# Feature-major weight products as two 64-row halves of the TensorE array

### What is the reference?

```python
for i in range(DEPTH):                       # DEPTH = 2
    hn = rms_norm(h, mix_norm_w[i])
    mix = nsa_mixer(hn, ...) if i % 2 == 0 else ssd_mixer(hn, ...)
    h = h + mix
    h = h + swiglu(rms_norm(h, ffn_norm_w[i]), ffn_w_gate[i], ffn_w_up[i], ffn_w_down[i])

def swiglu(h, w_gate, w_up, w_down):         # 1024 -> 2816 -> 1024
    return (jax.nn.silu(h @ w_gate) * (h @ w_up)) @ w_down
```

### What does the change do?

Each block of 128 contraction rows is taken as two halves of 64 array rows. In the first turn over a chunk's blocks, the upper half multiplies into one output tile and the lower half into the other, each in its own PSUM bank; the two halves' matmuls alternate in program order. In the second turn, the halves change tiles, after a wait until both halves' last matmul of the first turn is done. There are twice as many matmuls, each of 64 rows and 512 columns. Both tiles are finished, and their `products` counted, at the end of the second turn, and both `before` waits stand at the start of the chunk. In the residual products, whose tiles gather several chunks, every other chunk begins with the halves the other way round (`flip`).

```diff
--- before.py
+++ after.py
@@ -252,6 +252,7 @@
         hi_done = sem("weights_hi_done")
         lo_done = sem("weights_lo_done")
         products = sem("products_done")
+        halves_done = sem("row_halves_done")
         evac = sem("tiles_evacuated")
         masks_cast, zeroed, sq_done, acc_done, colsum_done, mean_done, rstd_done, diag_done, rbc_done = map(
             sem, ("masks_cast", "square_sum_zeroed", "squares_done", "square_sum_done", "colsum_done",
@@ -354,25 +355,40 @@
 
                 return lambda kt: pe.wait_ge(xl_done, 8 * L + kt + 1)
 
-            def chunk_F(n, i, per, x, ks, banks, first, last, before=None, between=None, each=None):
+            def chunk_F(n, i, per, x, ks, banks, first, last, before=None, between=None, each=None, flip=0):
 
                 pe.wait_ge(lo_done, at(n + 1, i, per))
                 s = n % 2
+                turns = 2 * (n - CHUNK["nsa_out"] - (9 if n > CHUNK["dt"] else 0))
                 for m in range(2):
                     if before:
                         before(m)
-                    o = ps[:, banks[m], :]
+                for turn in range(2):
+                    if turn:
+                        pe.wait_ge(halves_done, at(turns + 2, i, 2 * per))
                     for k, kt in enumerate(ks):
-                        w = slice(k * 256 + m * P, k * 256 + (m + 1) * P)
-                        if each and m == 0:
+                        if each and turn == 0:
                             each(kt)
-                        hi, lo = x(kt)
-                        oo = o if len(hi.shape) == 2 else o.rearrange("p (a b) -> p a b", b=P)
-                        ins = split_product(oo, (wh[:, s, w], wl[:, s, w]), (hi, lo),
-                                            first and k == 0, last and k == len(ks) - 1)
-                    ins.then_inc(products, 1)
+                        tiles = []
+                        for half in ((0, 1), (1, 0))[turn ^ flip]:
+                            m = half ^ turn ^ flip
+                            r = slice(half * 64, (half + 1) * 64)
+                            w = slice(k * 256 + m * P, k * 256 + (m + 1) * P)
+                            o = ps[:, banks[m], :]
+                            hi, lo = x(kt)
+                            if len(hi.shape) == 3:
+                                o = o.rearrange("p (a b) -> p a b", b=P)
+                            tiles.append((o, wh[r, s, w], wl[r, s, w], hi[r], lo[r]))
+                        for o, wa, _, hi, _ in tiles:
+                            mm(o, wa, hi, start=first and turn == k == 0, stop=False)
+                        for o, wa, _, _, lo in tiles:
+                            mm(o, wa, lo, start=False, stop=False)
+                        for o, _, wb, hi, _ in tiles:
+                            ins = mm(o, wb, hi, start=False, stop=last and turn == 1 and k == len(ks) - 1)
+                            if k == len(ks) - 1:
+                                ins.then_inc(products if turn else halves_done, 1)
                     if between:
-                        between(m)
+                        between(turn)
 
             def chunk_T(n, i, per, ks, width, first, last, before=None, each=None, bank=0):
 
@@ -455,7 +471,7 @@
                             if ready and q == 1:
                                 ready()
                             chunk_F(n0 + p * len(ks) + q, i, per, x, range(starts[q], starts[q] + nk),
-                                    (2 * p, 2 * p + 1), q == 0, q == len(ks) - 1, before=free, between=between)
+                                    (2 * p, 2 * p + 1), q == 0, q == len(ks) - 1, before=free, between=between, flip=q % 2)
                 if late:
                     turn(0)
                     turn(1)
```

### What did one profiled run look like?

How to read it: one execution, slowest core, us unless ns; L and a number is a source line. 1 busy time by engine, 2 the same in 40 slices (tenths; PEclk the granted TensorE clock), 3 DMA queues, 4 the chain that set the end, 5 groups by cost and what they waited for, 6 DMA issues and landing times.

```text
span 1636.8 us, 20914 instructions
## 1 busy us (share of the span) xinstructions
PE 1531.7 (94%) x7565; PEld 1234.3 (75%) x7565; DVE 869.6 (53%) x1265; ACT 631.8 (39%) x895; POOL 252.7 (15%) x288
## 2 busy tenths in 40 slices
PE   5989898977999999999999999998799999999999
PEld 4777676756788888788888877676587888887887
DVE  4556757583444444433388766788623544444222
ACT  4435546463344434322323353445122443443111
POOL 4223141300200000000100025666311000000000
PEclk9989989899999999999999999999699999999999
DMA  7200101011222222222222221111022222222222
GB/s 305 77 26 2 52 0 51 0 52 52 77 80 99 103 89 90 103 103 103 103 103 78 102 77 52 53 51 52 1 80 100 77 103 99 81 101 103 103 103 77
DMA packets 19199, 129.47 MB, mean 79 GB/s; under 512 B 2257, under 2 KB 2897, under 8 KB 4561
## 3 DMA queue, kind: packets, MB, share of 16 engines
q1 hardware_dynamic: 19008, 126.75, 21.7%
q10 hardware_dynamic: 144, 2.10, 0.4%
HBM read 126.74 MB, written 2.10 MB: 79 GB/s over the span
## 4 chain that ended last, share of the span: by engine, by line
PE 81%; DVE 6%; issue 6%; POOL 5%; ACT 2%; DVEq 0%; POOLq 0%; ACTq 0%
PE ps L349 22%; PE ps L351 21%; PE ps L350 21%; PE ps L610 3%; PE ps L593 2%; PE ps L758 2%; PE ps L573 2%; POOL Lx L1708 2%; DVE sm L1353 1%; PE ps L538 1%; DVE Pm L1366 1%; PE ps L539 1%; POOL sqacc L1634 1%; PE ps L589 1%; PE ps L730 1%
## 5 line engine op out<-in xcount | busy, mean ns | idle before, releaser
L1136 DVE TENSOR_TENSOR wl<-wraw,wh 128x2048 fp32r<-128x2048 f32 x112 | 264.6, 2362 | 276.5 <-ACT wh L813 276.4
L349 PE MATMUL ps<-xh,wh 128*128 128x512 f32 (+2 forms) x912 | 358.7, 393 | 6.1 <-DVE xl L1146 3.4
L351 PE MATMUL ps<-xh,wl 128*128 128x512 f32 (+2 forms) x912 | 355.9, 390 | 0.0
L350 PE MATMUL ps<-xl,wh 128*128 128x512 f32 (+2 forms) x912 | 355.6, 390 | 0.0
L813 ACT ACTIVATE wh<-wraw 128x2048 fp32r<-128x2048 f32 x112 | 213.9, 1910 | 186.4 <-PE ps L351 176.6
L349 PEld LDWEIGHTS ps<-xh,wh 128*128 128x128 f32 (+2 forms) x912 | 170.5, 187 | 44.3 <-issue 4.5
L350 PEld LDWEIGHTS ps<-xl,wh 128*128 128x128 f32 (+2 forms) x912 | 170.6, 187 | 37.1 <-issue 0.7
L351 PEld LDWEIGHTS ps<-xh,wl 128*128 128x128 f32 (+2 forms) x912 | 170.3, 187 | 37.0
L349 PE MATMUL ps<-hh,wh 128*128 128x512 f32 x352 | 137.7, 391 | 4.1 <-DVE hid L1216 4.1
L351 PE MATMUL ps<-hh,wl 128*128 128x512 f32 x352 | 137.6, 391 | 0.0
L350 PE MATMUL ps<-hl,wh 128*128 128x512 f32 x352 | 137.6, 391 | 0.0
(11 more groups left out here) (257 smaller groups left out, 2575.5 us busy)
## 6 DMA issues: line engine op xcount, KB each, us to landing
wraw<-wstream SPq DMA_DIRECT2D x112, 1024.0 KB, 4.8
cw<-cw_in SPq DMA_DIRECT2D x1, 4096.0 KB, 18.5
xT<-xT_in SPq DMA_DIRECT2D x4, 512.0 KB, 9.0
xT<-xT_in ACTq DMA_DIRECT2D x1, 2048.0 KB, 7.7
out<-xT SPq DMA_DIRECT2D x8, 256.0 KB, 6.2
rows<-rows_in SPq DMA_DIRECT2D x1, 276.0 KB, 11.2
tri<-tri_in SPq DMA_DIRECT2D x1, 192.0 KB, 9.9
cmask<-cmask_in SPq DMA_DIRECT2D x1, 128.0 KB, 10.6
```

What stands on the lines that cost most here:

```text
L349: mm(o, wa[0], xa[0], start=start, stop=False)
L350: mm(o, wa[0], xa[1], start=False, stop=False)
L351: return mm(o, wa[1], xa[0], start=False, stop=stop)
L1136: TTo(wl[:, s, :], wraw[:, s, :], wh[:, s, :].bitcast(F32), ALU.subtract).then_inc(lo_done, 1)
```

### How long did it take before?

| | |
|---|---|
| median of 3 runs | 1629.15 us (1628.17 to 1640.37) |
| profiled execution | 1638.64 us |
| its span in the profile | 1636.8 us |
| mean granted TensorE clock in it | 0.97 of full speed |
| PE (matmul) busy | 1531.7 us, 94% |
| PEld (weight load) busy | 1234.3 us, 75% |
| DVE (VectorE) busy | 869.6 us, 53% |
| ACT (ScalarE) busy | 631.8 us, 39% |
| chain that ended last | PE 81%, of which the three passes of `split_product` 22%, 21%, 21% |

### What happened to the run time?

Run time went up by 12.3%.

The kernel after took 1834.66 us (median of 4 runs, 1830.78 to 1839.71), against 1634.29 us for the kernel before (median of 4): a ratio of 1.123, 95% interval 1.1191 to 1.1269, or about 200 us more. The forecast was 1756 us.

What follows compares the result with a forecast made beforehand. The prediction took TensorE to bound the kernel (81% of the chain of waits). From 1629 us, less 20 for pairs, plus 32 for swaps, 100 for FFN waits and 15 for clock and convolution, it gave about 1756 us, between 1700 and 1840.

Steps and rivals of the forecast that it cites:

- Pairs at 0.222 us, 20 us gained: In the 4320 weight matmuls: overlapping 64-row pairs start about 0.222 us apart instead of 0.227, gaining 20 us.
- one after another: In the weight products: halves run serially, 4320 further matmuls of 0.227 us, some 2740 us in all; chance 6%.
- The swap, 0.35 us on each of 92 chunks, 32 us: At mid-chunk: the array drains, then a semaphore and a load not fetched ahead; 0.35 us a chunk, 32 us.
- The wait for the hidden tiles, 20 times 4.7 us, 94 us, and 6 us where down begins: In the FFNs: TensorE idles 4.7 us at gate chunks until VectorE finishes both hidden tiles; 94 us, plus 6 at down.
- A lower clock and the convolution's later tiles, 15 us together: Behind the gaps and in the convolution: a lower TensorE clock and later finished tiles add 15 us.
- The rival account: In the follow-ups: halves themselves cost the time; late completion alone under 1660 us, halves without the wait over 1780 us.

### Why the time came out 79 us above the forecast

The main cause of the 200 us is the order of completion. The change finishes both output tiles of a chunk at its end, where the first tile used to be finished half a chunk earlier. In the FFN the next gate chunk waits for both hidden tiles of the up chunk, so VectorE's steps on both (and ScalarE's copy between them) now run while TensorE stands still. With 128-row matmuls as before, but both tiles counted as finished only at the chunk's end and both waits for free banks put at its start, the kernel took 1797.43 us, 160 us over its 1637.37 us. With the halves and the swap left in, but the gate chunk waiting only until its own banks had been read (the wait for the hidden tiles stood one chunk later), the kernel took 1696.83 us instead of 1834.66.

Point by point:

- **Pairs at 0.222 us, 20 us gained: wrong.** The forecast expected a pair of 64-row matmuls to start a little sooner than one 128-row matmul does. In the trace of after a pair takes 0.227 us, the same as the one matmul before. Two weight loads in a pair instead of one did not slow it, and overlap of the halves did not speed it. What holds the rate at 0.227 us and not at 0.213, half of the 0.427 us at the lower clock level, wasn't tried. The halves did not run one after another either, which the forecast had put at some 2740 us. The Trainium skill says that tiles of the array load weights and multiply independently of one another (TensorEngine Tiling (Array Packing), Key Properties); the trace agrees, since two matmuls of 512 columns start within 0.227 us.
- **The swap, 0.35 us on each of 92 chunks, 32 us: right in kind, about right in size.** At the swap, in mid-chunk, TensorE waits for its own last matmuls before the halves change tiles. The trace shows 0.37 us there. One wait for the previous matmul added to the kernel before, without halves, showed 0.33 us at each and 24 us in the whole run (1660.97 against 1637.37 us).
- **The wait for the hidden tiles, 20 times 4.7 us, 94 us, and 6 us where down begins: right.** The trace has 22 such waits, 103.8 us in all. Each of the 20 spreads two matmul starts to about 5.1 us (4.7 at the first of each FFN) where 0.227 would do, 97 us; those ahead of down are 5.2 us each, against 4.1 us for both before, so 6.3 us more.
- **A lower clock and the convolution's later tiles, 15 us together: the step that was mis-sized.** In the first FFN each of the ten waits is followed by 6 to 14 pair starts about 0.427 us apart, the 1.2 GHz level, 100 in all; what these starts are late by adds up to 21.5 us. Filling the waits with useless matmuls took away next to none of their length, but the clock stayed up and the two up products became 20.5 and 23.3 us shorter: 44 us for the clock alone, as much as the late starts add up to (21.5 and 22.5 us). The two waits ahead of down, which were not filled, are each followed by 9 such starts, another 4 us. The stage of the convolved Mamba input grew by 6.7 us, of which its 12 swaps are 4.4. So the term was some 50 us and not 15. The granted clock fell after TensorE had stood idle for 4.3 to 4.7 us, and did not fall where the same time was filled. The Trainium skill tells of bursts of matmuls parted by waits, whose clock drops at each (TensorE: Matmul & The Clock Gate, HAM oscillation — how this bites in real kernels); the trace agrees, with 0.91 granted over the first FFN's up product against 1.00 before.

The sum with the measured terms: nothing for the pairs, 34 us for the swaps (92 times 0.37), 97 and 6 us for the waits, 44 us for the clock, 181 us of the 201 us between the spans. Of the remaining 20 us, 4 are the slow starts behind the two waits ahead of down, and the stretch of the Mamba scan has 8.7 us; it holds no changed product, and its granted clock is 0.91 against 0.94. It was as long, 229.8 us, in the kernel with halves but without the FFN's wait, and took 227.3 us at a granted clock of 0.93 in the one with the useless matmuls. Why it runs at a lower clock there, and where the last 7 us lie, stays open.

Set against the forecast, 5 of the 79 us are the kernel before, which took 1634.29 us where the forecast had 1629. The pairs that won nothing are 20 us, the swaps and the waits 5 us together. The rest, some 49 us, is the 44 us of the lower clock above the 15 us allowed for it, and the 20 us that the sum of the measured terms leaves over.

The rival account, that the halves with twice the matmuls cost the time by themselves, holds for the smaller part only: without the wait they stand at a ratio of 1.0372 (1.0313 to 1.0431), some 59 us, in which the swaps' drain is 24 to 34 us.

### What carries over to other kernels?

Interleaving two output tiles so that both end together makes every consumer's chain start at the end of the chunk: before doing it, look for the next wait on that consumer, and ask whether it still has half a chunk of matmuls to hide behind. A bank's next writer should wait for the bank's own reader and not for a later step of the same chain: here that exchange, with the wait for the later step moved to the next chunk, brought back 138 us. A full 128-row product gained nothing here from being cut into two row halves (0.227 us either way), and each wait of TensorE for its own last matmul cost a drain of 0.33 to 0.37 us.

### What did the runs show of the hardware that was not expected?

A wait of 4.7 us on TensorE cost about 6.9 us: 4.86 us of lost starts and, on the mean of the first FFN's ten, 2.1 us more at the 1.2 GHz level behind it (21.5 us over ten waits). Twenty matmuls without use, 4.78 us long, in the same place kept the clock up and made the kernel 45 us faster (1834.66 to 1789.86 us).
